# Plain fp32 products on landed weights in the first layer's gated unit, MLP and key/value projection

## The diff under test

Every product of three fp32r matmuls on split operands becomes one plain fp32 matmul on the slab as it landed and on the whole tokens. All splitting of weights and tokens is gone from ScalarE, VectorE and GpSimd. The six slots (two landed, two high, two low) become eight landed slots, each freed by the last product that reads it. The hidden layer is double-buffered in the place of its two parts, and the order of some groups around the norms changes: the last four tiles of the gated unit (before, two) run chunk by chunk, and so do all four key slabs (before, two). The stores of the own keys move from SyncE's queue to ScalarE's.

```diff
-        self.raw, self.hi, self.lo = sb("wraw"), sb("whi", F32R), sb("wlo", F32R)
+        self.raw = c.enter_context(nc.sbuf_tensor(f"{name}_wraw", [P, SLOTS1, KT * WC], F32))   # SLOTS1 = 8
...
-        if n >= 2:
-            sp.wait_ge(free or self.lo_ready, count or n - 1)
+        if n >= SLOTS1:
+            sp.wait_ge(free, count)
         for dst, src in pieces:
-            sp.dma_start(dst, src).then_inc(self.landed[n % 2], 16)
+            sp.dma_start(dst, src).then_inc(self.landed[n % SLOTS1], 16)
...
-def three_pass(pe, out, lhs, rhs, first, last):
-    pe.matmul(out, lhs[0], rhs[0], start=first, stop=False)
-    pe.matmul(out, lhs[1], rhs[0], start=False, stop=False)
-    return pe.matmul(out, lhs[0], rhs[1], start=False, stop=last)
...
+        def freed(n):
+            if n < W1:
+                return pair_done, glu_end[n]
+            if n < KV0:
+                e, j = divmod(n - W1, 4)
+                if j < 2:
+                    return up_done, e * UP + up_end(e, j)
+                return down_done, e * DOWN + down_end(e, j - 2)
+            return done, end[n - KV0]
...
             def up(e, first, last):
                 for g in range(first, last):
                     f, n = ups[e][g]
-                    st.wait_cut(pe, W1 + 4 * e + f // 2)
+                    st.wait_landed(pe, W1 + 4 * e + f // 2)
...
                     for k in range(KT):
-                        q = three_pass(pe, out, [x[:, k, (f % 2) * P:(f % 2 + 1) * P] for x in w],
-                                       [x[:, k, chunk(n)] for x in (m.hhi, m.hlo)], k == 0, k == KT - 1)
+                        q = pe.matmul(out, w[:, k, (f % 2) * P:(f % 2 + 1) * P], m.h[:, k, chunk(n)],
+                                      start=(k == 0), stop=(k == KT - 1))
...
                         elif what == "v":
-                            q = three_pass(pe, m.ps[:, g % 6, 0:WC], [y[:, k, start:start + P] for y in x], [y[:, k, :] for y in w], *ends)
+                            q = pe.matmul(m.ps[:, g % 6, 0:WC], m.h[:, k, start:start + P], w[:, k, :], start=ends[0], stop=ends[1])
...
@@ the hidden layer on ScalarE and VectorE
-                    act.activation(relu[:, g % 2], m.ps[:, g % 6, 0:CH], ACT.Relu).then_inc(relu_ready, 1)
-                    act.wait_ge(bank_free, e * TURN + g + 1)
-                    act.copy(khi[:, f, chunk(n)], sq[:, g % 2]).then_inc(hid_hi, 1)
+                    act.activation(relu[:, g % RELU], m.ps[:, g % 6, 0:CH], ACT.Relu).then_inc(relu_ready, 1)
...
-                    v.scalar_tensor_tensor(sq[:, g % 2], m.ps[:, g % 6, 0:CH], 0.0, relu[:, g % 2], ALU.max,
+                    v.scalar_tensor_tensor(m.kk[:, e % 2, f, chunk(n)], m.ps[:, g % 6, 0:CH], 0.0, relu[:, g % RELU], ALU.max,
                                            ALU.mult).then_inc(bank_free, 1)
...
@@ the state scan: a turn's last step on VectorE
-                v.wait_ge(g_hi, i + 1)
...
-                    q = tt(dst(m.hlo), src, dst(m.hhi).bitcast(F32), ALU.subtract)
-                q.then_inc(g_lo, 1)
```

More of the change, by code:

```diff
@@ L45 @@
 RING = 12
+SLOTS1 = 8
 TW = OWN + ST
@@ L534, in ssm_block @@
             S("s_u_turned"), S("s_w_turned"), S("s_k_done"), S("s_xx_done"), S("s_g_turned"), S("s_st_done"))
[L535 to L536 removed]
+        u_out, w_out, gelu_out, h_out = S("s_u_out"), S("s_w_out"), S("s_gelu"), S("s_h_out")
+        gen, kb_ready, pq_ready, xs_out, st_copied = (S("s_gen"), S("s_kb"), S("s_pq"), S("s_xs_out"), S("s_st_cp"))
         rot_ready, rot_used, zero_ready = S("s_rot"), S("s_rot_used"), S("s_zero")
@@ L540, in ssm_block @@
                  (es[:, :, 0:1], 0.0), (ec[:, :, 0:1], 1.0),
-                 (m.hhi[:, :, SEQ + ST:NT].bitcast(F32), 0.0), (m.hlo[:, :, SEQ + ST:NT].bitcast(F32), 0.0)]
+                 (m.h[:, :, SEQ + ST:NT], 0.0)]
         blk = c.enter_context(nc.Block())
@@ L665, in turn @@
                 act.wait_ge(g_turned, i + 2)
-                act.copy(m.hhi[:, bass.ds(i, 1), 0:SEQ].rearrange("p o (c t) -> p (o t) c", t=L),
+                act.copy(m.h[:, bass.ds(i, 1), 0:SEQ].rearrange("p o (c t) -> p (o t) c", t=L),
                          m.ps[:, 0:2, :].rearrange("p u (t c) -> p (u t) c", c=NCK))
-                act.copy(m.hhi[:, bass.ds(i, 1), SEQ:SEQ + ST].rearrange("p o (b t) -> p (o t) b", t=ST),
-                         m.ps[:, 6, 0:ST].rearrange("p (t b) -> p t b", b=NB)).then_inc(g_hi, 1)
+                act.copy(m.h[:, bass.ds(i, 1), SEQ:SEQ + ST].rearrange("p o (b t) -> p (o t) b", t=ST),
+                         m.ps[:, 6, 0:ST].rearrange("p (t b) -> p t b", b=NB)).then_inc(h_out, 1)
             regroup(0)
@@ L718, in turn @@
                 pe.wait_ge(w_out, i + 1)
-                pe.wait_ge(g_lo, i + 1)
+                if i >= 1:
+                    pe.wait_ge(h_out, i)
                 for g in range(GB):
@@ L752, in _ @@
             turns(pe, turn)
-            pe.wait_ge(g_lo, KT + 1)
+            pe.wait_ge(h_out, KT)
             pe.transpose(m.ps[0:G, 0, 0:P], last_state[:], m.ident[:]).then_inc(st_done, 1)
@@ L857, in __init__ @@
     def __init__(self, nc, c, name):
-        sb = lambda n, d=F32: c.enter_context(nc.sbuf_tensor(f"{name}_{n}", [P, 2, KT * WC], d))
-        self.raw, self.hi, self.lo = sb("wraw"), sb("whi", F32R), sb("wlo", F32R)
+        self.raw = c.enter_context(nc.sbuf_tensor(f"{name}_wraw", [P, SLOTS1, KT * WC], F32))
         signal = c.enter_context(semaphores(nc))
-        self.landed = [signal(f"{name}_landed0"), signal(f"{name}_landed1")]
-        self.hi_ready, self.lo_ready = signal(f"{name}_hi_ready"), signal(f"{name}_lo_ready")
+        self.landed = [signal(f"{name}_landed{n}") for n in range(SLOTS1)]
@@ L891, in wait_landed @@
[L891 to L895, removed]
-    def parts(self, n, k):
-        return tuple(x[:, n % 2].rearrange("p (k n) -> p k n", k=k) for x in (self.hi, self.lo))
-def three_pass(pe, out, lhs, rhs, first, last):
-    pe.matmul(out, lhs[0], rhs[0], start=first, stop=False)
-    pe.matmul(out, lhs[1], rhs[0], start=False, stop=False)
-    return pe.matmul(out, lhs[0], rhs[1], start=False, stop=last)
+        return sum(32 if i < KT else 16 for i in range(n % SLOTS1, n + 1, SLOTS1))
@@ L908, in chunk, with wait_landed @@
+    def wait_landed(self, pe, n):
+        pe.wait_ge(self.landed[n % SLOTS1], self.landed_by(n))
+    def parts(self, n, k):
+        return self.raw[:, n % SLOTS1].rearrange("p (k n) -> p k n", k=k)
 def chunk(n):
@@ L924, in glu_halves @@
 def glu_halves(a, st, t):
-    view = st.raw[:, t % 2].rearrange("p (h k n) -> p h k n", h=2, n=P)
+    view = st.raw[:, t % SLOTS1].rearrange("p (h k n) -> p h k n", h=2, n=P)
     return [(view[:, h], w[0].rearrange("(k p) n -> p k n", p=P)[:, :, t * P:(t + 1) * P])
@@ L931, with __init__ @@
 class Norm:
-    def __init__(self, S, name, n, pool_tiles):
-        self.n, self.pool_tiles = n, pool_tiles
+    def __init__(self, S, name, n):
+        self.n = n
         (self.mean_done, self.centred, self.squared, self.var_done, self.std_ready, self.scaled, self.samples_ready,
-         self.h_ready, self.hi_ready, self.pool_low, self.dve_low) = (S(f"{name}_{step}") for step in (
-             "mean", "centred", "squared", "var", "std", "scaled", "samples", "h", "hi", "pool_low", "dve_low"))
+         self.h_ready) = (S(f"{name}_{step}") for step in (
+             "mean", "centred", "squared", "var", "std", "scaled", "samples", "h"))
     def work(self, m, i):
@@ L985, in scale @@
             coef = lambda x: x[:, self.n, :, 1:NC2].to_broadcast([P, KT, NS])
-            dst = self.work(m, i)[:, :, LASTP:CH]
+            dst = m.h[:, :, SEQ:NT]
             ch(v.tensor_tensor(dst, m.x[:, :, SEQ:NT], coef(m.cs), ALU.mult))
@@ L993, in modulate, with wait_input @@
         width = LASTP if i == NCH - 1 else CH
-        work = self.work(m, i)
         for k in range(KT):
-            q = act.activation(work[:, k, 0:width], m.x[:, k, i * CH:i * CH + width], ACT.Identity,
+            q = act.activation(m.h[:, k, i * CH:i * CH + width], m.x[:, k, i * CH:i * CH + width], ACT.Identity,
                                scale=m.cs[:, self.n, k, 0:1], bias=m.cb[:, self.n, k, 0:1])
         q.then_inc(self.h_ready, 1)
-        act.wait_ge(self.h_ready, i + 1)
+    def wait_input(self, pe, i):
+        pe.wait_ge(self.h_ready, i + 1)
         if i == NCH - 1:
[L1001 to L1020, removed]
+            pe.wait_ge(self.samples_ready, 1)
 def modulations(v, ch, m):
@@ L1073, in first_layer_block @@
         sig, prod = m.pair[:, 0:2], m.pair[:, 2:4]
-        relu, sq = m.pair[:, 0:2], m.pair[:, 2:4]
+        relu, RELU = m.pair, 4
         pair_done, sig_ready, pair_out, x_done, glu_sums = S("pair"), S("sig"), S("pair_out"), S("x_done"), S("glu_sums")
-        up_done, down_done, relu_ready, bank_free, hid_hi, hid_lo, mlp_sums, gained = (
-            S("up"), S("down"), S("relu"), S("free"), S("hid_hi"), S("hid_lo"), S("mlp_sums"), S("gained"))
```

(198 more changed lines are left out.)

24 lines of the change are left out of this document (2 added, 22 removed).

## The computation

```python
# inside _ssm_mixer
g = jax.nn.gelu(y)
out = (g @ w_glu_a) * jax.nn.sigmoid(g @ w_glu_b)
...
# inside _trunk, layer 0
x = _layer_norm(ALPHA * x + (1.0 + gate_m) * out, p['ln_g'][layer, 0], p['ln_b'][layer, 0])
h = x * (1.0 + scale_f) + shift_f
hid = jnp.square(jax.nn.relu(h @ p['mlp_w1'][layer]))
x = _layer_norm(ALPHA * x + (1.0 + gate_f) * (hid @ p['mlp_w2'][layer]),
                p['ln_g'][layer, 1], p['ln_b'][layer, 1])
if layer == N_A_LAYERS - 1:
    mkv = (sc @ p['w_ada_kv'] + p['b_ada_kv']).reshape(nb, 1, 2, D_MODEL)
    hkv = x * (1.0 + mkv[:, :, 1]) + mkv[:, :, 0]
    kv = hkv @ p['w_kv']
```

## Baseline

| | us |
|---|---|
| time, median of 3 | 1917.13 (1916.12 to 1949.06) |
| the profiled execution's own time | 1920.29 |
| its span, slowest core (core 1) | 1918.3 |
| spans of the 8 cores | 1896.9 to 1918.3 |
| TensorE matmul busy | 1736.7 (91%) |
| TensorE weight load busy | 1559.5 (81%) |
| VectorE busy | 718.6 (37%) |
| GpSimd busy | 600.6 (31%) |
| ScalarE busy | 402.1 (21%) |

### Profiler output for the unedited kernel

How to read it: one execution, slowest core, us unless ns; L and a number is a source line. 1 busy time by engine, 2 the same in 40 slices (tenths; PEclk the granted TensorE clock), 3 DMA queues, 4 the chain that set the end, 5 groups by cost and what they waited for, 6 DMA issues and landing times. The chain is left out here.

```text
span 1918.3 us, 26605 instructions; the slowest of 8 cores (1896.9 to 1918.3 us)
## 1 busy us (share of the span) xinstructions
PE 1736.7 (91%) x11377; PEld 1559.5 (81%) x11377; DVE 718.6 (37%) x1326; ACT 402.1 (21%) x608; POOL 600.6 (31%) x593
## 2 busy tenths in 40 slices
PE   5669898886999999999999999999989999487997
PEld 1536555555999889999999999999989999357997
DVE  7556566751211545141323232222274111382202
ACT  1112322222211451213021212122142000051000
POOL 2066665540233333424242323233531010320000
PEclk9679999997999999999999999999999999788998
DMA  9075676746111002111112111111111121535990
GB/s 236 7 209 161 180 192 193 187 112 174 42 53 45 23 23 67 44 45 45 45 45 66 45 44 45 44 45 44 45 44 31 32 82 45 137 89 172 270 323 15
DMA packets 168232, 179.60 MB, mean 94 GB/s; under 512 B 11553, under 2 KB 151393, under 8 KB 168116
## 3 DMA queue, kind: packets, MB, share of 16 engines
q1 hardware_dynamic: 165380, 170.47, 30.6%
q0 software_dynamic: 2384, 7.21, 1.5%
q10 hardware_dynamic: 352, 0.23, 0.0%
HBM read 171.84 MB, written 1.84 MB: 91 GB/s over the span
## 5 line engine op out<-in xcount | busy, mean ns | idle before, releaser
L903 PE MATMUL ps<-hhi,first_whi 128*128 128x344 f32 x1344 | 436.2, 325 | 9.9 <-DVE pair L1326 3.6
L905 PE MATMUL ps<-hlo,first_whi 128*128 128x344 f32 x1344 | 432.2, 322 | 0.0
L904 PE MATMUL ps<-hhi,first_wlo 128*128 128x344 f32 x1344 | 432.1, 322 | 0.0
L888 POOL TENSOR_TENSOR first_wlo<-first_wraw,first_whi 128x2048 fp32r<-128x2048 f32 x47 | 216.9, 4614 | 431.4 <-ACT first_whi L882 431.4
L903 PEld LDWEIGHTS ps<-hhi,first_whi 128*128 128x128 f32 x1344 | 255.4, 190 | 12.1 <-issue 8.7
L904 PEld LDWEIGHTS ps<-hhi,first_wlo 128*128 128x128 f32 x1344 | 255.2, 190 | 0.9 <-issue 0.2
L905 PEld LDWEIGHTS ps<-hlo,first_whi 128*128 128x128 f32 x1344 | 255.2, 190 | 0.0
L903 PE MATMUL ps<-kk,first_whi 128*128 128x344 f32 x768 | 247.1, 322 | 1.7 <-POOL first_wlo L888 1.1
L905 PE MATMUL ps<-kk,first_whi 128*128 128x344 f32 x768 | 245.5, 320 | 0.0
L904 PE MATMUL ps<-kk,first_wlo 128*128 128x344 f32 x768 | 244.3, 318 | 0.0
L882 ACT CAST first_whi<-first_wraw 128x2048 fp32r<-128x2048 f32 x48 | 91.5, 1905 | 413.8 <-PE ps L905 322.9
(11 more groups left out here) (415 smaller groups left out, 2325.4 us busy)
## 6 DMA issues: line engine op xcount, KB each, us to landing
wada<-w_ada_in SPq DMA_DIRECT2D x48, 1024.0 KB, 7.5
first_wraw<-mlp_w_in SPq DMA_DIRECT2D x32, 1024.0 KB, 5.4
e_raw<-mlp_w_in SPq DMA_DIRECT2D x32, 1024.0 KB, 19.4
wada<-w_ada_kv_in SPq DMA_DIRECT2D x8, 1024.0 KB, 5.6
first_wraw<-w_kv_in SPq DMA_DIRECT2D x8, 1024.0 KB, 6.5
xnat<-x_prompt_in SPq DMA_DIRECT2D x8, 512.0 KB, 5.7
tz<-low SPq DMA_DIRECT2D x64, 64.0 KB, 2.8
first_wraw<-ssm_w_glu_a_in SPq DMA_DIRECT2D x8, 512.0 KB, 4.2
```

Source lines behind the costliest of these rows:

```text
L888: pool.tensor_tensor(self.lo[:, n % 2], self.raw[:, slot % 2], self.hi[:, n % 2].bitcast(F32), ALU.subtract).then_inc(self.lo_ready, 1)
L903: pe.matmul(out, lhs[0], rhs[0], start=first, stop=False)
L904: pe.matmul(out, lhs[1], rhs[0], start=False, stop=False)
L905: return pe.matmul(out, lhs[0], rhs[1], start=False, stop=last)
```

## Timing with the edit

New time over old: 1.1157, so slower.

The changed kernel is slower: the ratio of its time to the time before is 1.1157, with a 95% interval of 1.112 to 1.1193. Two runs took 2139.64 and 2135.01 us beside 1916.62 us, the median before; three others, of 2304 to 2491 us, had one die at a granted clock of 0.80 to 0.88 and are left out of the ratio.

The account below looks back on a forecast made before the run. The prediction took TensorE to bound the kernel where the change acts: 1917 us plus 253 us of longer products (230 and 23) minus 20 us given back made 2150 us, between 2118 and 2178, with chance 0.97 for slower.

Parts of the forecast that it names:

- The bound: From 840 to 1560 us TensorE is busy for 710.8 of 720 us, so nearly all added product time lengthens the kernel.
- The price of a product: On 2112 products of 344 columns, plain fp32 takes 0.58 us against 0.471 us, 0.109 us longer each: +230 us.
- about three: Cycles a column at 2.4 GHz claimed for three fp32r passes together, against four for a plain fp32 product.
- The values: The 288 value products of 256 columns each lengthen by about three quarters of the 344-column difference: +23 us.
- What comes back: TensorE idle time, 13 us at most in MLP and keys, about 10 us elsewhere, plus some scan time: 20 us together.
- the state scan: Its eight turns each lose a subtraction of 2 us, mostly off the path; counted within the 20 us given back.
- the removed work: Work taken off ScalarE, VectorE and GpSimd, all under 40% busy, gives nothing beyond the 20 us given back.
- The other side: Long runs of plain fp32 go at 0.157 us an instruction, making the time about 1530 us; chance of faster 0.02.

## Afterwards

### Why the prediction was right

- **The cause.** The kernel is slower because a plain fp32 product of 344 columns occupies TensorE for 0.58 us, where the three fp32r passes that it replaces take 0.47 us, and TensorE has next to no idle time in that stretch (it was busy for 1164.1 of 1184.7 us before). The product stretch took 1184.7 us with splitting and three passes, 1408.8 us with splitting and plain products, 1172.2 us without splitting and with three passes, and 1411.1 us without splitting and with plain products. So the form is worth +224 or +239 us; everything else in the change is worth -13 or +2 us.
- **The bound.** The prediction took TensorE as the limit of this stretch, as it was busy for 710.8 of 720 us in the longest part of it. This held: it is busy for 1402 of 1411 us after.
- **The price of a product.** The prediction took 0.58 us from seven plain instructions of the same shape in the norm (2.19 us), and 0.471 us from the pace of the passes, so +0.109 us on 2112 products, 230 us. Measured: 0.289 us an instruction, 0.578 us a product, so +0.107 us and 226 us; the estimate was 4 us high. In columns this is 0.840 ns for each plain instruction, 2.02 cycles at 2.4 GHz and 4.03 for the product; a fp32r pass took 0.157 us, 1.10 cycles a column and 3.3 for three. The prediction called those "about three", which is low, but its sum used the 0.471 us. It had averaged the 0.157 us over a stretch that also holds some norm and value instructions; thirty passes in a row have the same pace, so the mixture did no harm here, by luck. The saving that the number of instructions promises (two for three) is not there, since each plain one takes almost twice as long.
- **The values.** The prediction scaled the difference to the 256 columns of the value products, +23 us. Measured: 0.43 us for three times 0.119 us, which is +0.076 us on 288 products or 22 us.
- **What comes back.** The prediction took 20 us, nearly all of TensorE's idle time and a little of the state scan. This is the term that was mis-sized: +226 and +22 us of products and a growth of 219.5 us of the span leave about 29 us. Of these, 12 us are idle time (20.6 to 8.7 us; the rest of it stayed), about 10 us are granted clock, which was 0.96 to 0.97 in the gated unit and around the norms before and 0.99 to 1.00 after, and about 7 us lie outside the stretch. The clock's share was not in the sum. These 9 us more and products that cost 5 us less than forecast account for the 12 us between the forecast of 2150 us and the measured 2137.8 us of the span. That 20 us came as near to 29 is in part luck, as too much idle time stood in for a clock term that was missing.
- **Where the idle time went.** The prediction listed the idle time as given back and named no cause beside the removed work. The kernel with all the splitting and plain products idles only 6.3 us of its stretch, at clock 1.00. So the longer products themselves hide those waits, and in the plain form the removed splitting on ScalarE, VectorE and GpSimd (147 us less of ScalarE and 317 us less of GpSimd in the span) gave nothing in this stretch. With three passes the new structure, without the splitting, was worth 13 us.
- **Outside the stretch.** On the two slowest cores the first product starts 1.6 us earlier and the time behind the last is 5 us shorter. Over all cores it starts at 452.3 to 460.4 us before and at 446.1 to 456.2 us after, which fits the lighter scan; no run took the scan's part alone, and the 5 us are not explained.
- **The other side.** Had plain instructions run at the fp32r pace of 0.157 us, the time would have been about 1530 us, by the prediction's estimate. No run shows that pace for plain fp32 at 344 columns.

### What to carry to other kernels

Before replacing split fp32r products by plain fp32, find one plain product of the same width in the trace and compare its start-to-start pace, doubled for its two instructions, with three passes; the count of matmuls says nothing. Here plain loses at 344 columns (0.58 to 0.47 us) and at 256 (0.43 to 0.36 us), and wins at 172 (0.29 to 0.33 us at full clock, read from a few us of the trace). Where TensorE is busy 98% of a stretch, work taken off the other engines can give back little: here 13 us with three passes, of idle time and of the clock that was lost beside it, and nothing with plain products, which hid those waits by being longer.

### What was not expected of the hardware

With the MLP's products cut to 172 columns, fp32r passes ran at a granted clock of 0.50 (1.2 GHz) for over 900 us while TensorE was busy for 908.9 of 911 us, after a wait of about 7 us; from 1000 to 1100 us all eight cores show 0.50. The same width in plain fp32 was at 0.50 only briefly on the slowest core, after a wait of about 5 us; from 740 to 790 us two cores were at 0.81 and six at 1.00, and from 990 to 1040 us all were at 1.00. In the kernel with all columns and three passes the granted clock was 1.00 in most of the MLP; its last wait in front of it was shorter, about 3 us. So halving the columns of three passes made the whole kernel slower by 256 us (2174.07 us, where the full width took 1917.72 us on the same chip). Whether the width or the wait before it holds the clock down is not shown. The Trainium skill, "TensorE: Matmul & The Clock Gate", section "Part 1: The HAM clock gate", says that the throttled state is the default and that activity releases it; the full-width traces agree with that (0.99 to 1.00 with TensorE busy), and this one shows an engine that the profile calls fully busy and that was not released.
